# Attention scores past memory by pairs of heads that alternate between the two halves of the rows

### What does this kernel compute?

```python
def memory_attention(q, mem_kv):            # first and second mixer
    b, s, _ = q.shape
    q = q.reshape(b, s, MEM_HEADS, MEM_HEAD_DIM)          # 4 heads of 64
    k, v = (t.reshape(b, N_MEM, MEM_HEADS, MEM_HEAD_DIM) for t in jnp.split(mem_kv, 2, axis=-1))
    sc = jnp.einsum("bqhd,bmhd->bhqm", q, k).astype(jnp.float32) * MEM_HEAD_DIM ** -0.5
    p = jax.nn.softmax(sc, axis=-1).astype(v.dtype)
    return jnp.einsum("bhqm,bmhd->bqhd", p, v).reshape(b, s, MEM_WIDTH)

def diff_attention(...):                    # last mixer
    ...
        sc = jnp.einsum('bqhmd,bkhmd->bhmqk', qblk, k).astype(jnp.float32) * scale + bias
        sc = jnp.where(dist >= 0, sc, NEG_INF)
        p = jax.nn.softmax(sc, axis=-1)
        a = p[:, :, 0] - lam * p[:, :, 1]
        return jnp.einsum('bhqk,bkhd->bqhd', a.astype(v.dtype), v)
...
```

### Which lines change?

In the first and second mixer the scores of two heads (one pair) are now one step: for each block of 128 queries the even head's product is followed by the odd head's, so the rows used alternate between the two halves. The first step waits for what the first and second head waited for before, the second for the exponentials of both heads of the first pair. The four steps in TensorE's list become two: each stands where the even head's scores stood. In the last mixer the four products of a head are put in another order, the two maps (two neighbouring groups of 32 rows) in turn. Operands, results, banks, and the steps of the other engines stay.

```diff
-            def m0_scores(u):
-                if u == 0:
+            def m0_scores(j):
+                if j == 0:
                     pe.wait_ge(S["mem_evac"], 2)
-                elif u == 1:
                     pe.wait_ge(S["gate_sb"], 2)
                 else:
-                    pe.wait_ge(S["att_e"], u - 1)
-                r = slice(64 * (u % 2), 64 * (u % 2) + 64)
+                    pe.wait_ge(S["att_e"], 2)
                 for q in range(TB):
-                    last = f32mm(bank(2 + u % 2)[:, q * SEQ:(q + 1) * SEQ], QM[r, u // 2, q * P:(q + 1) * P], MEM_K[0][r, u // 2, :])
-                last.then_inc(S["att_s"], 1)
+                    for i in range(2):
+                        last = f32mm(bank(2 + i)[:, q * SEQ:(q + 1) * SEQ], QM[HALVES[i], j, q * P:(q + 1) * P], MEM_K[0][HALVES[i], j, :])
+                        if q == TB - 1:
+                            last.then_inc(S["att_s"], 1)
...
             m0_scores(0)
             level_first(5)
             level_turn(4)
-            m0_scores(1)
             query_products(2)
             turn_keys(1)
             level_second(5)
...
             m0_turn(0)
-            m0_scores(2)
+            m0_scores(1)
             level_second(6)
-            m0_scores(3)
             m0_values(0)
             m0_turn(1)
...
-            def m1_scores(u):
-                if u < 2:
+            def m1_scores(j):
+                if j == 0:
                     pe.wait_ge(S["qm_ready"], 2)
                 else:
-                    pe.wait_ge(S["att_e"], MH + u - 1)
-                r = slice(64 * (u % 2), 64 * (u % 2) + 64)
+                    pe.wait_ge(S["att_e"], MH + 2)
                 for q in range(TB):
-                    last = f32mm(bank(5 - 2 * (u % 2))[:, q * SEQ:(q + 1) * SEQ], QM[r, u // 2, q * P:(q + 1) * P], MEM_K[1][r, u // 2, :])
-                last.then_inc(S["att_s"], 1)
+                    for i, r in enumerate((slice(0, HALF), slice(HALF, P))):
+                        last = f32mm(bank(5 - 2 * i)[:, q * SEQ:(q + 1) * SEQ], QM[r, j, q * P:(q + 1) * P], MEM_K[1][r, j, :])
+                        if q == TB - 1:
+                            last.then_inc(S["att_s"], 1)
...
             latent_block(0)
             m1_scores(0)
             latent_block(1)
-            m1_scores(1)
             m1_turn(0)
             query_block(0, 0, bank(0)[:, 0:SEQ])
             query_block(0, 1, bank(0)[:, SEQ:]).then_inc(S["uq_ps"], 1)
             m1_values(0)
-            m1_scores(2)
+            m1_scores(1)
             m1_turn(1)
             query_block(0, 2, bank(1)[:, 0:SEQ]).then_inc(S["uq_ps"], 1)
             query_block(0, 3, bank(2)[:, 0:SEQ])
             m1_values(1)
-            m1_scores(3)
             latent_lengths()
...
             def df_scores(u):
                 if u:
                     pe.wait_ge(S["df_in"], u)
-                for m in range(2):
-                    a = 64 * (u % 2) + 32 * m
-                    r = slice(a, a + 32)
+                a = 64 * (u % 2)
+                for m, r in enumerate((slice(a, a + 32), slice(a + 32, a + 64))):
                     f32mm(bank(4 + m, P), ZQ[r, u // 2, 0:P], ZQ[r, 2 + u // 2, 0:P])
+                for m, r in enumerate((slice(a, a + 32), slice(a + 32, a + 64))):
                     last = f32mm(bank(4 + m)[:, P:3 * P], ZQ[r, u // 2, P:], ZQ[r, 2 + u // 2, :])
                 last.then_inc(S["df_s"], 1)
```

### Where does the old version spend its time?

One profiled execution on the slowest core, in us unless ns is written; L12 is line 12 of the kernel. 1 busy time (PEld: TensorE's weight loads), 2 busy tenths in 40 slices (PEclk: granted clock), 3 DMA queues, 4 the chain that ended last, 5 costly groups with the idle time before them and its releaser, 6 DMA issues.

```text
span 1335.2 us, 16992 instructions
## 1 busy us (share of the span) xinstructions
PE 1319.5 (99%) x7120; PEld 1108.8 (83%) x7120; DVE 767.2 (57%) x975; ACT 696.3 (52%) x938; POOL 5.6 (0%) x13
## 2 busy tenths in 40 slices
PE   7999999999999999999999999999999999999998
PEld 6888888888988888888787888888888898788887
DVE  5544547767457544464454457755555798754443
ACT  6544448675555444474443466555444757644443
POOL 0000000000000000000000000000000000000000
PEclk9999999999999999999999999999999999999999
DMA  8554545422047555545344531467555434455551
GB/s 331 201 185 176 186 148 189 158 98 94 33 164 288 190 189 189 189 169 203 132 164 151 202 129 68 140 226 266 186 187 187 149 129 156 164 189 188 188 189 60
DMA packets 35004, 228.07 MB, mean 171 GB/s; under 512 B 3884, under 2 KB 6188, under 8 KB 8560
## 3 DMA queue, kind: packets, MB, share of 16 engines
q1 hardware_dynamic: 32784, 218.30, 45.7%
q0 software_dynamic: 1008, 6.04, 1.2%
q10 hardware_dynamic: 1136, 2.66, 0.6%
HBM read 225.92 MB, written 2.11 MB: 171 GB/s over the span
## 4 chain that ended last, share of the span: by engine, by line
PE 95%; ACT 2%; DVE 2%; issue 1%; DMA 0%; SPq 0%; ACTq 0%; DVEq 0%
PE ps L2005 25%; PE ps L2007 25%; PE ps L2006 25%; PE ps L1920 8%; PE ps L2096 2%; PE ps L1931 1%; PE ps L2038 1%; PE ps L2046 1%; PE ps L2051 1%; PE ps L2061 1%; PE ps L400 1%; PE ps L402 1%; PE ps L401 1%; ACT w_hi_part L456 1%; PE ps L1978 1%
## 5 line engine op out<-in xcount | busy, mean ns | idle before, releaser
L1203 DVE TENSOR_TENSOR w_lo_part<-w_raw,w_hi_part 128x2048 fp32r<-128x2048 f32 (+1 forms) x208 | 472.2, 2272 | 374.7 <-ACT w_hi_part L456 374.6
L456 ACT ACTIVATE w_hi_part<-w_raw 128x2048 fp32r<-128x2048 f32 (+1 forms) x207 | 392.8, 1898 | 337.3 <-PE ps L2007 328.0
L2005 PE MATMUL ps<-w_hi_part,x_hi 128*128 128x512 f32 (+1 forms) x1040 | 406.4, 391 | 0.8 <-DVE w_lo_part L1203 0.5
L2007 PE MATMUL ps<-w_hi_part,x_lo 128*128 128x512 f32 (+1 forms) x1040 | 398.7, 383 | 0.0
L2006 PE MATMUL ps<-w_lo_part,x_hi 128*128 128x512 f32 (+1 forms) x1040 | 397.9, 383 | 0.0
L2007 PEld LDWEIGHTS ps<-w_hi_part,x_lo 128*128 128x128 f32 x1040 | 195.4, 188 | 39.1
L2005 PEld LDWEIGHTS ps<-w_hi_part,x_hi 128*128 128x128 f32 x1040 | 195.6, 188 | 36.8 <-DVE w_lo_part L1203 0.7
L2006 PEld LDWEIGHTS ps<-w_lo_part,x_hi 128*128 128x128 f32 x1040 | 195.8, 188 | 35.8
L2005 PE MATMUL ps<-w_hi_part,h_hi_part 128*128 128x512 f32 x464 | 185.6, 400 | 0.0
L2007 PE MATMUL ps<-w_hi_part,h_lo_part 128*128 128x512 f32 x464 | 181.3, 391 | 0.0
L2006 PE MATMUL ps<-w_lo_part,h_hi_part 128*128 128x512 f32 x464 | 180.7, 389 | 0.0
(11 more groups left out here) (396 smaller groups left out, 1036.7 us busy)
## 6 DMA issues: line engine op xcount, KB each, us to landing
w_raw<-in_tiles SPq DMA_DIRECT2D x203, 1024.0 KB, 4.8
w_raw<-in_tiles SPq DMA_DIRECT2D x3, 512.0 KB, 6.1
arena<-in_w_ukv POOLq DMA_DIRECT2D x1, 1536.0 KB, 11.8
arena<-in_w_dkv POOLq DMA_DIRECT2D x1, 1280.0 KB, 6.3
w_raw<-in_tiles SPq DMA_DIRECT2D x2, 536.0 KB, 3.8
x_res<-in_x SPq DMA_DIRECT2D x4, 256.0 KB, 5.1
arena<-in_mem ACTq DMA_DIRECT2D x1, 1024.0 KB, 6.6
bias_rows<-bias_line POOLq DMA_DIRECT2D x1, 1024.0 KB, 8.3
```

What stands on the lines that cost most here:

```text
L456: nc.scalar.activation(WH[:, n % RING, 0:w], RAW[:, n % RING, 0:w], ACT.Copy).then_inc(S["w_hi"], 1)
L1203: nc.vector.tensor_tensor(WL[:, n % RING, 0:w], RAW[:, n % RING, 0:w], WH[:, n % RING, 0:w], ALU.subtract).then_inc(S["w_split"], 1)
L2005: nc.tensor.matmul(o, a_hi, w_hi, start=start, stop=False, skip_group_check=True)
L2007: return nc.tensor.matmul(o, a_lo, w_hi, start=False, stop=stop, skip_group_check=True)
```

### How fast was the old version?

| | |
|---|---|
| time, median of 3 runs | 1334.09 us (1333.91 to 1339.26) |
| profiled execution | 1336.98 us, its span 1335.2 us |
| TensorE matmul (PE) | 1319.5 us busy, 99% of the span, 7120 instructions |
| TensorE weight load (PEld) | 1108.8 us, 83% |
| VectorE (DVE) | 767.2 us, 57% |
| ScalarE (ACT) | 696.3 us, 52% |
| GpSimd (POOL) | 5.6 us |
| DMA | 228.07 MB, mean 171 GB/s |
| mean granted clock of TensorE | 0.995 of full speed |

### What was predicted before the run?

The prediction took TensorE to bound the kernel (95% of the chain that ended last). Its terms, -4.0 - 0.4 + 0.6 + 0.3 = -3.5 us, gave 1330.6 us, range 1328.0 to 1333.4.

### Faster or slower?

The kernel now needs 0.5% less time.

| | before | after |
|---|---|---|
| median | 1334.16 us (11 runs, 1333.01 to 1339.26) | 1327.62 us (11 runs, 1327.23 to 1332.21) |
| span of the profiled execution | 1335.2 us | 1325.8 us |
| mean granted clock in it | 0.995 | 1.000 |

A forecast was written before the change was run, and what follows sets the result against it.

The forecast's parts named there:

- A pair takes 2.1 us and should take 1.1.: Scores of two heads, first and second mixer: each of four pairs gives 1.0 us, 4.0 in all.
- Alternating lets them run at once.: Changed score products: 64-row matmuls taking the two halves in turn may run two at once; a factor of two expected.
- in place of 0.4: Last mixer: 0.1 us gained per head, 0.4 in all, as the second map's first matmul already lies on other rows.
- 0.6 us are given back in the second mixer.: Second mixer, before the query block: TensorE gets there about 0.6 us too early and waits for ScalarE.
- the 0.3 us for later losses: Later work in the first and second mixer, moved up by a microsecond, may lose 0.3 us more.
- 4.0 + 0.4 us won, 0.6 + 0.3 given back: Whole sum: four pairs and last mixer won, query block's wait and later losses given back; -3.5 us.
- one of 34 ns: Trace group of 48 records, halves in turn, 1.61 us; taken as a case of two matmuls running at once.
- a doubt on whether halves overlap: Other side, from the 42-record group (2.45 us): if scores behave so, nothing is won, 1334.5 us; no separate chance given.

### Why was the prediction wrong?

The time fell by 6.5 us (ratio 0.9952, 0.994 to 0.9964), from 1334.16 to 1327.62 us; forecast were 3.5 us and at most 6.1. About half, 3.1 us, is the work that was taken off TensorE's list, and the prediction had this half nearly right. The other half, about 3.4 us, is TensorE's clock in the first mixer, of which the prediction's sum had no term. The 3.4 us are what is left of the 6.5, not a measurement by themselves: with the first mixer's part alone the kernel took 1330.27 us against 1335.11, a gain of 3.7 to 7.6 us of which 2.0 are its work.

**The main cause.** Joining two heads' score products makes them run at once on the two halves of the rows: eight records take 1.13 us where four did, and the two heads' starts lie 7 ns apart. That shortens TensorE's list by 3.1 us. In the first mixer it also changes what follows: in the profiled execution of before, the granted clock fell from 1.00 to 0.50 (2.4 to 1.2 GHz) for 10.2 us from 329.1 us, right behind the first pair, and between 326 and 339.4 us the kernel after gained 4.1 us on unchanged work, at a clock of 1.00. Whether it is the first pair that does this was tried by joining only this pair: 1331.67 us against 1334.44, a gain of 1.9 to 4.9 us by its interval, where its own work gives 1.1, and 5 of its 12 runs lie below the fastest run of before less that 1.1. Four of them had a mean clock of 1.000, against none above 0.998 in the 23 runs of before timed beside them; its one profiled execution was not of these and had a low stretch of 6.8 us. With only the second pair joined, which lies behind the low stretch, the time stayed (ratio 0.9992, 0.9979 to 1.0005) and the low stretch of 10.2 us with it; with only the later mixers changed the low stretch of 10.2 us was there too, and none of 11 runs had a mean clock above 0.997. So the first pair's joining is shown to be what frees the clock in some executions; by what it does so is not.

**"A pair takes 2.1 us and should take 1.1."** Right. A pair now takes 1.06 us to the next work. In the first mixer the first pair gained 1.15 us, the second 0.85, as 0.16 us of wait on ScalarE came up behind it.

**"Alternating lets them run at once."** The effect was right, the reason wrong. With the heads joined but not alternating the pair took 1.14 us all the same. In the groups tried, neighbours on different rows overlap without it. For the same reason the last mixer, where only the order was changed, gave 0.1 us in place of 0.4: its two maps were neighbours before, and their starts moved from 13 ns apart to 7. The Trainium skill, "TensorEngine Tiling (Array Packing)", section "Key Properties", says that different tiles can load weights and multiply in parallel. By that rule no alternation is needed, and the traces agree for neighbours (1.14 us for eight records); two heads with other work between them still took 1.06 us each. The Trainium skill, "TensorE: Matmul & The Clock Gate", section "Part 2: What happens when you issue a matmul", says that matmuls stay in program order and only weight loads are pulled ahead. This holds here at most for matmuls on the same rows: in the kernel without alternation the second head's first matmul started 0.31 us before the first head's second record, behind which it stands in the list, and the last records of the two heads, the fourth and the eighth of the list, started 14 ns apart. The measurement decides.

**"0.6 us are given back in the second mixer."** Right in kind, too small: TensorE waited 0.58 us for ScalarE's high part, but then again for VectorE's low part, and the second mixer's first pair kept nothing of its 1.05 us. Its second pair kept 1.05 us whole, so the 0.3 us for later losses came out at 0.2. The terms together are 3.1 us of gain, against 3.5.

**The step that failed: the clock.** The sum (4.0 + 0.4 us won, 0.6 + 0.3 given back) priced only the changed products and the waits behind them and left the clock of the work around them at nothing, without a reason. The prediction used a row that showed it. A group of 42 records, halves in turn, at 58 ns each stood beside one of 34 ns, and it was read as a doubt on whether halves overlap. The granted clock of that stretch was 0.50; at 1.00 the same group takes 1.44 us for 43 records, 33 ns each. The page's slices of the clock show 9 tenths or more all along, as the stretch falls half on one slice of 33 us and half on the next; windows of 2 us show it, and the mean clock of 0.995 said that something was there: 0.5% of 1335 us is 6.7 us of lost grant, or 13 us at half the clock, and 10.2 and 3.4 us are found. In its place the traces showed 4.1 us between the two pairs, and the medians about 3.4.

**What is chance and what is not.** The difference between the two profiled executions, 9.4 us, overstates the change: 0.5 us come from the start of the program, and 1.6 from a low stretch of 3.4 us at 257 us, ahead of all changed work, which other kernels' executions showed or lacked alike. The runs lie on levels. After the change 6 of 11 lie between 1327.2 and 1327.6 us at a mean clock of 0.999 or above, three near 1329.9 at 0.997, two at 1332.2 at 0.996. Adding the 3.1 us back to the fastest gives 1330.3 us for before at full clock, and the fastest of all runs of before is 1331.84. A low stretch of 6.8 us alone takes the mean clock to 0.997 (half of 6.8 in 1330), so a run at 0.999 or above had none of that length. Such were 19 of the 47 runs of the five kernels with a joined first pair, and 1 of 70 without one (47 of before, 11 with only the later mixers changed, 12 with only the second pair joined). So the difference is not chance of the profiled executions: a mean of 0.998 or less stands for some 4 us or more at the lower clock (an estimate from the rounded mean), which nearly every run without the joined pair had, and more than a third of those with it had not. The mean doesn't say where in a run a low stretch lies. The Trainium skill, "TensorE: Matmul & The Clock Gate", section "Part 1: The HAM clock gate", says that the clock's transitions depend on how the chip's observation falls on the start of the kernel, and so vary from run to run. That the runs lie on levels fits this; no run here varied the start.

**What stays open.** Why a shorter first pair makes the low stretch rarer or shorter isn't settled. Where in time the stretch falls may have a part: with the first pair joined, the two profiled executions with a low stretch behind it are the two that also had the one at 257 us, which delays all that follows, and the other three had neither; without the joined pair the stretch was there in all three, with the one at 257 us ahead of it in one. TensorE was busy by the profile for the ten microseconds before the clock fell, with two single heads on half the rows among its work. Fewer microseconds on half the rows, less time in small products altogether, or the shift of what follows would each fit. A kernel that keeps the time but fills the rows wasn't tried.

### What carries over to other kernels?

Put products that use different rows of the array next to one another in TensorE's list; in the groups tried here the order within the group hardly mattered (1.14 against 1.13 us), and one whose products were already together had almost nothing left to win (0.1 us for four heads). Before pricing a stretch of small products, read its granted clock in windows shorter than the page's slices: a group that took 2.45 us at 0.50 took 1.44 us at 1.00, and a change just ahead of such a stretch may shorten or remove it. And where work is taken from between two others, look at both operands of the next block, not only at the one that is ready first.

### What did the runs show of the hardware that was not expected?

- Two heads' products on different rows overlap though all of one head's stand first: starts 13 ns apart without alternating, 7 ns with it, 1.14 and 1.13 us for eight records.
- The clock fell to 0.50 for 10.2 us behind a stretch in which TensorE was shown busy for 10.00 of 10.00 us. At 1.00 the same work took 4.1 us less.
- Low stretches of one place have different lengths in different executions and kernels: 10.2 us in before, with only the later mixers changed and with only the second pair joined, 6.8 us in two of the kernels with a joined first pair, none in the other three with one, the kernel after among them.
